# A mixture-of-experts stage with four places for scaled results and nine for gathered rows

## The chip, the cores and the metric

One Trainium2 chip, all 8 cores, each with its own quarter of one of the two sequences. The cores run the same program and exchange nothing. The time is device microseconds of the slowest core; lower is better.

## What is computed

Two layers over x of shape (2, 8192, 1024), in float32. Each layer has a token mixer (gMLP gating and a causal convolution, not touched here) and then 16 SwiGLU experts, of which each token takes two:

```python
x = layer_norm(DEEPNORM_ALPHA * x + mix, ln1_g[l], ln1_b[l])
# grouped_moe: pick the best of 4 groups of 4 experts, then its top-2 experts; gates renormalised
h = jax.nn.silu(einsum('td,edf->tef', t, w_gate)) * einsum('td,edf->tef', t, w_up)
h = h * combine[:, :, None]          # only the two chosen experts carry weight
ffn = einsum('tef,efd->td', h, w_down)
x = layer_norm(DEEPNORM_ALPHA * x + ffn, ln2_g[l], ln2_b[l])
```

## The kernel before

A core has 17 tiles of 128 tokens (one of them a halo). In a layer the mixer runs over them in blocks, writes its result to HBM twice (`x1d` in float32, `x1b` in bfloat16), and computes the routing: for each expert a list of up to 384 token numbers, its slots, in `tcol` (three columns of 128 for an expert, `NJ = 3`). Slots that stay empty have a token number out of bounds, and the indirect transfers leave them out.

Then comes the expert stage, `experts(l)` on each engine, for e = 0 to 15 (in an order that goes round the four groups). Every engine has its own instruction stream, and semaphores tie them:

- GpSimd gathers the 3 x 128 rows of an expert from `x1b` into tiles of `xi_b` (indirect DMAs, L1806), and later adds the expert's results to `x1d` by three indirect DMAs that accumulate (L1819). Both kinds, and the weights that it loads itself with a cast from float32, go through its one DMA queue, q0. Its order for an expert e is: gathers of expert e+2, for e = 10, 11, 12 a weight unit (L1610), then the scatter-adds of e. The gathers of experts 0 and 1 and three weight units come ahead of the loop. A gather for expert e+2 waits for the transposes that have read the same tile two experts before (`p_xg`).
- SyncE loads the other weight units (1 MB each, three per expert, already cast to bfloat16 in the mixer stage and staged in HBM) into 15 slots, each as soon as its slot is free (L1975); this is queue q1.
- TensorE, for each expert: gate and up products (L713, L716, four column groups of 2 x 8 matmuls, 384 columns wide where the expert has over 256 tokens, else 256), the transposes of the next expert's rows (`rows(l, e + 1)`, L701), and the down product (L758 for tiles 0 and 1; L764 for tile 2 or, with at most 256 tokens, one small matmul per half, L768).
- ScalarE: silu of the gate product (L990), the copy of the first transposed tile (L994), and the left half of each output tile, scaled by the gate values, into a place of `yo_b` (L1001). VectorE: the product with up (L1060), the other two transposed tiles (L1482), the right half of each output tile (L1053). Layer 0 has work for the next layer's mixer between its experts too: parameter transposes, bias rows, convolution matrices.

Output tile n = 3e + j goes into place n % NYO of `yo_b`; both engines wait until the scatter-add that last read this place has landed (event `ya`, number n - NYO). Gathered tile n goes into `xi_b[n % 6]`. These tiles are zeroed by VectorE ahead of the first gather (L1472), after which it waits for the gate values' transposes and copies `tcol` (L1476), on which GpSimd waits.

`SHARED` (L67) names events that share one semaphore on an engine; their order on that engine is fixed.

Of the kernel before, what the change touches and what calls it, by code (L numbers as in the profile page):

```python
# [7 lines left out]
BF16 = mybir.dt.bfloat16  # L8
# [5 lines left out]
D = 1024  # L14
# [3 lines left out]
NE = 16  # L18
# [48 lines left out]
for _family, _names in (("setup", "c_eps c_gseg c_ident c_utri g_ident g_pm01 ids pidx pm_ch pm_par pm_pidx pt_par pt_wsp pcol pcopy "  # L67
                                  "wmt ch brow rowf dk halo0 wsp xi0"),
                        ("route", "rx rexp eb cnt gab flag p_route tcol tcol_ p_gate"),
                        ("x32", "p_lg p_x32"), ("ms", "ms0 ms"), ("gn", "gn1 gn"), ("res", "res lv"), ("final", "flv fmean fin fsum fsq flr"), ("xl", "fl"), ("small_", "out"), ("fill", "gseg"), ("l1", "l2"), ("gv", "vv"), ("sq", "gln gr gth sq"), ("p_u", "p_u p_v"), ("st", "st"), ("lv", "lv2"), ("lr", "lr2")):  # L70
    for _name in _names.split():
        SHARED[_name] = _family

# [76 lines left out]
def build_pass(known):  # L150
# [37 lines left out]
    with ExitStack() as es:  # L188
# [109 lines left out]
        xg_b = [R.take((128, 8, CAP), BF16) for _ in range(2)]  # L298
        hT_b = [R.take((128, 4, CAP), BF16) for _ in range(2)]
        sb_b = [R.take((128, CAP), F32) for _ in range(2)]  # L300
        NYO = 6
        yo_b = [R.take((128, D), F32) for _ in range(NYO)]
        xi_b = [R.take((128, D), BF16) for _ in range(6)]
        R = Region(arena, MOE0, AW)
        fxT = R.take((128, 8, TOK), BF16)
        fh = R.take((128, 4, 512), BF16)
# [28 lines left out]
        def trbank(bank):  # L335
            return ps[:, bank, :].bitcast(BF16).rearrange("p (a b) -> p a b", a=8)
# [73 lines left out]
        def tensor_program(pe):  # L410
# [283 lines left out]
            def rows(l, e):  # L694
                for j in range(NJ):
                    bank, was = small("xg", l, e, j)
                    if was:
                        pe.wait_ge(*at(*was))
                    pe.wait_ge(*at("xi", l, e, j))
                    for k in range(8):  # L700
                        ins = pe.transpose(trbank(bank)[:, k, :], xi_b[(3 * e + j) % 6][:, k * 128:(k + 1) * 128], identb[:, :])  # L701
                    ins.then_inc(*on("p_xg", l, e, j))

            def gate_up(l, e, n, kept):
# [337 lines left out]
        def vector_program(dve):  # L1042
# [425 lines left out]
            def experts(l):  # L1468
                for i in range(NT - 3, NT):
                    dve.wait_ge(*at("xbs", l, i))  # L1470
                for q in range(6):
                    ins = dve.memset(xi_b[q], 0.0)  # L1472
                ins.then_inc(*on("xi0", l))
                bank = bankof["tcol", l]
                dve.wait_ge(*at("p_gate", l))
                dve.tensor_copy(out=tcol[:, :], in_=ps[:, bank, 128:128 + NSEG]).then_inc(*on("tcol_", l))  # L1476
                dve.tensor_copy(out=gcol[:, :], in_=ps[:, bank, 0:NSEG]).then_inc(*on("tcol", l))  # L1477

                def xg_out(e):
                    for j in (1, 2):  # L1480
                        dve.wait_ge(*at("p_xg", l, e, j))
                        dve.tensor_copy(out=xg_b[e % 2][:, :, j * 128:(j + 1) * 128], in_=trbank(bankof["xg", l, e, j])).then_inc(  # L1482
                            *on("xg", l, e, j))

                xg_out(0)
                for e in range(NE):
                    if e >= 2:
                        dve.wait_ge(*at("p_y", l, e - 2, 2, 1))
                    for fc in range(4):
                        dve.wait_ge(*at("silu", l, e, fc))  # L1490
                        dve.wait_ge(*at("p_up", l, e, fc))
                        tt(hT_b[e % 2][:, fc, :], sb_b[fc % 2], ps[:, 4 if fc % 2 == 0 else 7, 0:CAP], ALU.mult).then_inc(*on("hT", l, e, fc))
                    if e + 1 < NE:
                        xg_out(e + 1)
                    if l + 1 < DEPTH and e == 6:
                        params_a(l + 1)
                    if l + 1 < DEPTH and e == 8:
                        params_b(l + 1)
                    for j in range(NJ):
                        q = ORDER[e] * NJ + j  # L1500
                        if (3 * e + j) >= NYO:
                            dve.wait_ge(*at("ya", l, 3 * e + j - NYO))
                        dve.wait_ge(*at("p_y", l, e, j, 1))
                        tsc(yo_b[(3 * e + j) % NYO][:, 512:1024], ps[:, bankof["y", l, e, j, 1], :], gcol[:, q:q + 1], None, ALU.mult).then_inc(
                            *on("y", l, e, j, 1))
                    if l + 1 < DEPTH:
                        if e == 4:
                            dve.memset(rowf, 0.0).then_inc(*on("rowf", l + 1))
                        if e == 9:
                            rows_of_bias(l + 1)  # L1510
                        if e == 13:
                            conv_matrices(l + 1, 0)
                            conv_matrices(l + 1, 1)
                        if e == 14:
                            conv_matrices(l + 1, 2)
                            conv_matrices(l + 1, 3)
# [64 lines left out]
        def gpsimd_program(pool):  # L1581
# [218 lines left out]
            def gather(l, e):  # L1800
                for j in range(NJ):
                    n = 3 * e + j
                    q = ORDER[e] * NJ + j
                    if n >= 6:
                        pool.wait_ge(*at("p_xg", l, e - 2, j))
                    pool.indirect_dma_start(  # L1806
                        out=xi_b[n % 6], out_offset=None, in_=x1b, in_offset=bass.IndirectOffsetOnAxis(ap=tcol[:, q:q + 1], axis=0),
                        bounds_check=token_bound, oob_is_err=False).then_inc(*land("xi", n % 6, l, e, j))

            def scatter_add(l, e):  # L1810
                for j in range(NJ):
# [11 lines left out]
            def experts(l):  # L1823
                for i in range(NT - 3, NT):
                    pool.wait_ge(*at("xbs", l, i))
                for i in range(NT - NX, NT):
                    pool.wait_ge(*at("x1s", l, i))
                pool.wait_ge(*at("xi0", l))
                pool.wait_ge(*at("tcol_", l))
                gather(l, 0)  # L1830
                gather(l, 1)
                for u in ((9, 10, 11), (8, 9, 11))[l]:
                    load_unit(l, u)
                for e in range(NE):
                    if e + 2 < NE:
                        gather(l, e + 2)
                    if l + 1 < DEPTH and e == 5:
                        mask_spatial(l + 1)
                    if e in (10, 11, 12):
                        load_unit(l, 35 + e)  # L1840
                    scatter_add(l, e)
                    if l + 1 < DEPTH and e == 13:
                        load_mixer(l + 1, 0)
                        load_mixer(l + 1, 1)
# [261 lines left out]
```

## Time and profile before

| | us |
|---|---|
| median of 3 runs | 1819.22 (1810.25 to 1838.25) |
| the profiled execution | 1816.28 |
| its slowest core, 3, first to last instruction | 1814.7 |
| its fastest core, 6 | 1776.1 |
| TensorE busy on core 3 | 1335.4 (74%) |
| granted TensorE clock, mean of core 3 | 0.840 |

The profile is one execution on core 3. On that core the expert stage of layer 0 lies between about 552 and 900 us, that of layer 1 between 1421 and 1748 us. Busy time is what an instruction takes, without waits; DMA share is the mean busy share of the core's 16 DMA engines; a wait is named by the instruction that waited and the last thing that it waited for. Clock 1.0 is 2.4 GHz, 0.5 is 1.2 GHz, and values between are means over a stretch.

### The profile page before, as it was taken

The page shows a single profiled execution, that of the slowest core. Times are in us where ns is not written, and L with a number is a line of the kernel's source. Part 1 is how long each engine was busy: PE and PEld are TensorE (multiplying, and loading weights), DVE is VectorE, ACT ScalarE, POOL GpSimd, SP SyncE. Part 2 cuts the span into 40 slices and gives each one's busy share as a digit, 9 for nine tenths or more (in the row PEclk, how much of TensorE's full clock was granted, in tenths as well). Part 3 has the DMA queues.
Part 4 walks back from the last instruction along what each step waited for, and adds up shares of the span by engine and source line. Part 5 has one row for each costly group of instructions (what it writes and reads, how often), then busy time and mean ns, then how long its engine had stood idle before and what let it go on. Part 6 is the DMA issues. An engine that isn't in the chain of part 4 may idle for free.

```text
span 1814.7 us, 29518 instructions; the slowest of 8 cores (1776.1 to 1814.7 us)
## 1 busy us (share of the span) xinstructions
PE 1335.4 (74%) x9566; PEld 959.7 (53%) x9566; DVE 832.8 (46%) x1985; ACT 583.3 (32%) x916; POOL 638.6 (35%) x760
## 2 busy tenths in 40 slices
PE   2599999988726769777547988989882575889920
PEld 2487776766514445554246766767652343556510
DVE  3546564444652223344345667556455221333337
ACT  1454443433202222222125543444330121222325
POOL 1432324222524334353224332443243332435323
PEclk9799989988857879798868989899885687999965
DMA  9999999999859999799559999999998899999575
GB/s 188 126 142 138 146 135 125 135 148 136 131 79 177 267 278 258 180 182 191 100 154 114 122 141 137 137 124 123 153 137 143 168 262 270 244 265 177 105 194 224
DMA packets 72357, 301.96 MB, mean 166 GB/s; under 512 B 17790, under 2 KB 19318, under 8 KB 49900
## 3 DMA queue, kind: packets, MB, share of 16 engines
q0 software_dynamic: 39168, 164.11, 64.6%
q1 hardware_dynamic: 32748, 135.29, 25.8%
q8 instruction: 103, 1.69, 0.4%
q14 instruction: 82, 0.67, 0.3%
q10 hardware_dynamic: 256, 0.20, 0.0%
HBM read 352.69 MB, written 154.04 MB: 279 GB/s over the span
## 4 chain that ended last, share of the span: by engine, by line
PE 36%; DMA 28%; DVE 12%; issue 9%; another core or an unknown queue 6%; POOL 4%; ACT 3%; DVEq 1%; SPq 0%; POOLq 0%; ACTq 0%
DMA arena<-x1b,tcol 13%; PE ps L538 6%; PE ps L758 5%; DMA arena<-x 4%; PE ps L713 4%; DMA x1d<-arena,tcol 3%; PE ps L611 3%; PE ps L716 3%; DVE arena L1057 3%; PE ps L488 3%; PE ps L585 3%; PE ps L490 2%; DMA arena<-x1d 2%; DMA x1d<-arena 2%
## 5 line engine op out<-in xcount | busy, mean ns | idle before, releaser
L1819 POOL DMA_INDIRECT x1d<-arena,tcol x96 | 153.4, 1598 | 368.5 <-ACT arena L1001 207.4
L538 PE MATMUL ps<-arena 128*128 128x256 bf16 (+1 forms) x2108 | 236.2, 273 | 4.8 <-issue 3.7
L538 PEld LDWEIGHTS ps<-arena 128*128 128x128 bf16 x2108 | 201.7, 98 | 33.1 <-issue 5.9
L713 PE MATMUL ps<-arena 128*128 128x384 bf16 (+1 forms) x1024 | 166.0, 307 | 29.6 <-DVE arena L1060 18.0
L1060 DVE TENSOR_TENSOR arena<-arena,ps 128x384 bf16<-128x384 f32 x128 | 70.6, 554 | 221.1 <-PE ps L716 177.6
L1590 POOL TENSOR_TENSOR lnr<-lnmv,mhalf 128x1 f32<-128x1 f32 x66 | 82.5, 1250 | 249.2 <-DVE lnmv L1053 216.6
L716 PE MATMUL ps<-arena 128*128 128x384 bf16 (+1 forms) x1024 | 164.1, 304 | 1.1 <-issue 1.1
L585 PE MATMUL ps<-arena 128*128 128x512 bf16 x528 | 132.8, 397 | 14.2 <-DVE arena L1057 12.2
L758 PE MATMUL ps<-arena 128*128 128x512 bf16 x512 | 137.1, 428 | 7.3 <-DVE arena L1060 5.4
L990 ACT ACTIVATE arena<-ps 128x384 f32<-128x384 f32 x128 | 62.9, 491 | 246.9 <-PE ps L713 199.0
L713 PEld LDWEIGHTS ps<-arena 128*128 128x128 bf16 x1024 | 101.0, 100 | 75.7 <-issue 35.1
L701 PE MATMUL ps<-identb,arena 128*128 128x128 bf16 x768 | 67.9, 253 | 95.4 <-DMA arena<-x1b,tcol 91.6
L1057 DVE SCALAR_TENSOR_TENSOR arena<-ps,pcol,arena 128x256 bf16<-128x256 f32 (+4 forms) x140 | 62.2, 466 | 146.3 <-POOL arena L1672 136.1
L716 PEld LDWEIGHTS ps<-arena 128*128 128x128 bf16 x1024 | 102.0, 100 | 42.7 <-issue 3.3
L1806 POOL DMA_INDIRECT arena<-x1b,tcol x96 | 99.4, 1036 | 55.0 <-DVE gcol L1477 29.6
L1053 DVE TENSOR_SCALAR arena<-ps,gcol 128x512 f32<-128x512 f32 x96 | 70.6, 750 | 102.3 <-PE ps L758 69.0
L1001 ACT ACTIVATE arena<-ps,gcol 128x512 f32<-128x512 f32 x96 | 66.0, 687 | 158.9 <-PE ps L758 139.6
L611 PE MATMUL ps<-wr,arena 128*128 128x16 f32 x528 | 92.4, 322 | 29.7 <-ACT arena L896 17.8
L701 PEld LDWEIGHTS ps<-identb,arena 128*128 128x128 bf16 x768 | 57.1, 114 | 106.3 <-issue 104.3
L611 PEld LDWEIGHTS ps<-wr,arena 128*128 128x128 f32 x528 | 91.2, 268 | 35.6 <-issue 35.2
L1057 DVE SCALAR_TENSOR_TENSOR arena<-arena,lnr,lnp 128x1024 f32<-128x1024 f32 x66 | 84.8, 1285 | 42.7 <-POOL lnr L1590 39.9
L1482 DVE COPY arena<-ps 128x1024 bf16<-128x1024 bf16 x64 | 42.6, 688 | 117.1 <-PE ps L701 115.0
(185 smaller groups left out, 2198.0 us busy)
## 6 DMA issues: line engine op xcount, KB each, us to landing
arena<-wst SPq DMA_DIRECT2D x66, 1024.0 KB, 20.9
wst<-w_gate POOLq DMA_DIRECT2D x22, 1024.0 KB, 48.0
wst<-w_up POOLq DMA_DIRECT2D x22, 1024.0 KB, 69.9
wst<-w_down POOLq DMA_DIRECT2D x22, 1024.0 KB, 49.6
x1d<-arena SPq DMA_DIRECT2D x33, 512.0 KB, 40.5
arena<-x1d SPq DMA_DIRECT2D x33, 512.0 KB, 13.7
arena<-w_gate POOLq DMA_DIRECT2D x10, 1024.0 KB, 19.3
arena<-w_up POOLq DMA_DIRECT2D x10, 1024.0 KB, 17.9
```

Source lines behind the costliest of these rows:

```text
L538: ins = pe.matmul(ps[:, bank, q * 256:q * 256 + n], M.Dk[cc][:, k, :], M.hb[b % 2][:, cc, k:k + n], start=k == 0, stop=k == CW - 1)
L585: pe.matmul(ps[:, bank0 + half, :], y[:, k, j * 128:(j + 1) * 128], M.wo[half][:, k, :], start=k == 0, stop=False)
L611: ins = pe.matmul(ps[:, bank, 0:NE], mixbuf[l].x32[:, k, :], wr[:, k, :], start=k == 0, stop=k == 7)
L701: ins = pe.transpose(trbank(bank)[:, k, :], xi_b[(3 * e + j) % 6][:, k * 128:(k + 1) * 128], identb[:, :])
L713: ins = pe.matmul(ps[:, pg, 0:n], Wg[:, k, fc * 128:(fc + 1) * 128], xg[:, k, 0:n], start=k == 0, stop=k == 7)
L716: ins = pe.matmul(ps[:, pu, 0:n], Wu[:, k, fc * 128:(fc + 1) * 128], xg[:, k, 0:n], start=k == 0, stop=k == 7)
L758: ins = pe.matmul(ps[:, bank, :], a, b, start=fc == 0, stop=fc == 3)
L1053: return dve.tensor_scalar(out=out, in0=in0, scalar1=s1, scalar2=None, op0=op0)
L1057: return dve.scalar_tensor_tensor(out=out, in0=in0, scalar=scalar, in1=in1, op0=op0, op1=op1)
L1590: return pool.tensor_tensor(out=out, in0=in_, in1=mhalf[:, 0:k], op=ALU.pow)
L1806: pool.indirect_dma_start(out=xi_b[n % 6], out_offset=None, in_=x1b, in_offset=bass.IndirectOffsetOnAxis(ap=tcol[:, q:q + 1], axis=0), bou ...
L1819: pool.indirect_dma_start(out=x1d, out_offset=bass.IndirectOffsetOnAxis(ap=tcol[:, q:q + 1], axis=0), in_=yo_b[n % NYO], in_offset=None, b ...
```

## The change

`NYO` goes from 6 to 4, the gathered rows get nine tiles (`NXI = 9`), and the gathers of an expert are issued three experts ahead of its scatter-adds instead of two: those of experts 0, 1 and 2 ahead of GpSimd's three weight units, and those of expert e+3 where those of e+2 were. A gather now waits for the transposes three experts before it, which are those of the same expert e as before. Nine tiles are zeroed in place of six. The events `silu`, `y` and `xg` share one semaphore per engine.

```diff
-                        ("x32", "p_lg p_x32"), ...
+                        ("y", "silu y xg"), ("x32", "p_lg p_x32"), ...
-        NYO = 6
+        NYO = 4
+        NXI = 9
         yo_b = [R.take((128, D), F32) for _ in range(NYO)]
-        xi_b = [R.take((128, D), BF16) for _ in range(6)]
+        xi_b = [R.take((128, D), BF16) for _ in range(NXI)]
...
-                        ins = pe.transpose(trbank(bank)[:, k, :], xi_b[(3 * e + j) % 6][:, k * 128:(k + 1) * 128], identb[:, :])
+                        ins = pe.transpose(trbank(bank)[:, k, :], xi_b[(3 * e + j) % NXI][:, k * 128:(k + 1) * 128], identb[:, :])
...
-                for q in range(6):
+                for q in range(NXI):
                     ins = dve.memset(xi_b[q], 0.0)
...
-                    if n >= 6:
-                        pool.wait_ge(*at("p_xg", l, e - 2, j))
+                    if n >= NXI:
+                        pool.wait_ge(*at("p_xg", l, *divmod(n - NXI, NJ)))
                     pool.indirect_dma_start(
-                        out=xi_b[n % 6], ...).then_inc(*land("xi", n % 6, l, e, j))
+                        out=xi_b[n % NXI], ...).then_inc(*land("xi", n % NXI, l, e, j))
...
                 gather(l, 0)
                 gather(l, 1)
+                gather(l, 2)
                 for u in ((9, 10, 11), (8, 9, 11))[l]:
                     load_unit(l, u)
                 for e in range(NE):
-                    if e + 2 < NE:
-                        gather(l, e + 2)
+                    if e + 3 < NE:
+                        gather(l, e + 3)
```

## Rows read from the trace of the kernel before

**Rows 1.** The page's busy times: us, share of the span, instructions.
```profile
PE 1335.4 (74%) x9566; PEld 959.7 (53%) x9566; DVE 832.8 (46%) x1985; ACT 583.3 (32%) x916; POOL 638.6 (35%) x760
```

**Rows 2.** Waits, 550 to 905 us: us in total, times, longest.
```profile
PE ps L701 <- DMA arena<-x1b,tcol: 47.4, 17, 6.6
```

**Rows 3.** Waits, 1420 to 1745 us.
```profile
PE ps L701 <- DMA arena<-x1b,tcol: 44.2, 18, 7.0
```

**Rows 4.** Windows: length, busy us by engine, granted clock, DMA share, GB/s.
```profile
592.00:688.00 96.00, 68.05 (x438) 43.62 (x436) 24.46 (x38) 20.21 (x32) 32.04 (x26) 0.79 0.99 272
...
1462.00:1545.00 83.00, 56.63 (x372) 36.17 (x372) 19.75 (x31) 17.66 (x28) 23.79 (x19) 0.82 0.98 263
...
1641.00:1741.00 100.00, 91.67 (x609) 54.90 (x606) 32.26 (x51) 28.28 (x46) 42.31 (x34) 0.96 0.70 127
```

**Rows 5.** Timeline of TensorE: start, us, work, idle before and releaser.
```profile
635.46 1.01 PE L701 MATMUL ps<-identb,arena 128*128 128x128 bf16 x8 [1.18 <-DMA arena<-x1b,tcol]
636.27 6.17 PE L758 MATMUL ps<-arena 128*128 128x512 bf16 x16
...
656.12 1.01 PE L701 MATMUL ps<-identb,arena 128*128 128x128 bf16 x8 [6.46 <-DMA arena<-x1b,tcol]
...
660.45 1.01 PE L701 MATMUL ps<-identb,arena 128*128 128x128 bf16 x8 [0.59 <-DMA arena<-x1b,tcol]
...
681.91 1.01 PE L701 MATMUL ps<-identb,arena 128*128 128x128 bf16 x8 [0.34 <-DMA arena<-x1b,tcol]
...
740.83 1.01 PE L701 MATMUL ps<-identb,arena 128*128 128x128 bf16 x8 [0.79 <-DMA arena<-x1b,tcol]
...
1468.16 1.01 PE L701 MATMUL ps<-identb,arena 128*128 128x128 bf16 x8 [1.76 <-DMA arena<-x1b,tcol]
...
1489.01 0.61 PE L701 MATMUL ps<-identb,arena 128*128 128x128 bf16 x8 [1.23 <-DMA arena<-x1b,tcol]
```

**Rows 6.** Timeline of GpSimd: its issues of s(2), s(3) and g(7).
```profile
615.77 1.62 POOL L1819 DMA_INDIRECT x1d<-arena,tcol  x1 [14.65 <-DVE arena L1053]
...
641.78 1.62 POOL L1819 DMA_INDIRECT x1d<-arena,tcol  x1 [16.74 <-issue]
...
672.25 1.07 POOL L1806 DMA_INDIRECT arena<-x1b,tcol  x1 [0.27 <-DMA x1d<-arena,tcol]
```

**Rows 7.** DMA queues, 620 to 660 us: packets, MB, share of 16 engines.
```profile
q1 hardware_dynamic: 1144, 8.32, 67.0%
q0 software_dynamic: 1132, 2.70, 33.9%
```

**Rows 8.** DMA queues, 820 to 860 us.
```profile
q0 software_dynamic: 2269, 7.35, 102.3%
```

**Rows 9.** The chain that ended last: start, us, what.
```profile
617.70 29.71 DMA x1d<-arena,tcol
...
796.87 25.35 DMA arena<-x1b,tcol
...
1583.27 17.38 DMA x1d<-arena,tcol
```

**Rows 10.** Timeline of VectorE at the start of layer 1's expert stage.
```profile
1415.64 0.91 DVE L1472 MEMSET arena<- 128x1024 bf16 x1 [0.16 <-issue]
1419.94 0.21 DVE L1476 CAST tcol<-ps 128x48 int32<-128x48 f32 x1 [3.38 <-PE ps L692]
```

**Rows 11.** Timeline of ScalarE: the copies of y(3,2), y(4,2), y(11,2), y(12,2), and layer 1's y(2,2).
```profile
642.59 0.69 ACT L1001 ACTIVATE arena<-ps,gcol 128x512 f32<-128x512 f32 x1 [0.23 <-PE ps L768]
...
667.04 0.69 ACT L1001 ACTIVATE arena<-ps,gcol 128x512 f32<-128x512 f32 x1 [0.23 <-PE ps L768]
...
808.04 0.69 ACT L1001 ACTIVATE arena<-ps,gcol 128x512 f32<-128x512 f32 x1 [1.04 <-PE ps L764]
...
829.09 0.69 ACT L1001 ACTIVATE arena<-ps,gcol 128x512 f32<-128x512 f32 x1 [0.23 <-PE ps L768]
...
1494.03 0.69 ACT L1001 ACTIVATE arena<-ps,gcol 128x512 f32<-128x512 f32 x1 [1.04 <-PE ps L764]
```

More of the change, by code:

```diff
@@ L69 @@
                         ("route", "rx rexp eb cnt gab flag p_route tcol tcol_ p_gate"),
-                        ("x32", "p_lg p_x32"), ("ms", "ms0 ms"), ("gn", "gn1 gn"), ("res", "res lv"), ("final", "flv fmean fin fsum fsq flr"), ("xl", "fl"), ("small_", "out"), ("fill", "gseg"), ("l1", "l2"), ("gv", "vv"), ("sq", "gln gr gth sq"), ("p_u", "p_u p_v"), ("st", "st"), ("lv", "lv2"), ("lr", "lr2")):
+                        ("y", "silu y xg"), ("x32", "p_lg p_x32"), ("ms", "ms0 ms"), ("gn", "gn1 gn"), ("res", "res lv"), ("final", "flv fmean fin fsum fsq flr"), ("xl", "fl"), ("small_", "out"), ("fill", "gseg"), ("l1", "l2"), ("gv", "vv"), ("sq", "gln gr gth sq"), ("p_u", "p_u p_v"), ("st", "st"), ("lv", "lv2"), ("lr", "lr2")):
     for _name in _names.split():
@@ L1803, in gather @@
                     q = ORDER[e] * NJ + j
-                    if n >= 6:
-                        pool.wait_ge(*at("p_xg", l, e - 2, j))
+                    if n >= NXI:
+                        pool.wait_ge(*at("p_xg", l, *divmod(n - NXI, NJ)))
                     pool.indirect_dma_start(
-                        out=xi_b[n % 6], out_offset=None, in_=x1b, in_offset=bass.IndirectOffsetOnAxis(ap=tcol[:, q:q + 1], axis=0),
-                        bounds_check=token_bound, oob_is_err=False).then_inc(*land("xi", n % 6, l, e, j))
+                        out=xi_b[n % NXI], out_offset=None, in_=x1b, in_offset=bass.IndirectOffsetOnAxis(ap=tcol[:, q:q + 1], axis=0),
+                        bounds_check=token_bound, oob_is_err=False).then_inc(*land("xi", n % NXI, l, e, j))
             def scatter_add(l, e):
```

## The prediction

> Names: g(e) is the three gathers of expert e, s(e) its three scatter-adds, y(e,j) the scaled copy of its output tile j (j = 0, 1, 2), P the time from one expert's outputs to the next's. q0 is GpSimd's DMA queue, which carries both; q1 is SyncE's, with the staged weights. All rows are of core 3, and of layer 0 unless said.
>
> **What bounds the kernel now.** The page comes first: TensorE is busy 74% of the span, so it is no bound all along [rows 1]. The diff touches the two expert stages only, about 552 to 900 us and 1421 to 1748 us, so next the waits of these two: TensorE's transposes (L701) wait 47.4 us in layer 0 and 44.2 us in layer 1 for gathered rows [rows 2, 3]. The windows then show where the machine is full: from 592 to 688 us and from 1462 to 1545 us the DMA engines are 98 to 99% busy at 263 to 272 GB/s, with a granted clock of 0.79 to 0.82; the last 100 us of layer 1 have 70% and 0.96 [rows 4].
>
> The view that decides is where gathers land, seen in the transposes that start on them (0.14 us later in the chain, left out here). The third tile of g(4) lands at 635.5, of g(5) at 660.4, of g(6) at 681.9 [rows 5]: 25.0 and 21.5 us apart, in which q0 serves one scatter batch and one gather batch. Was q0 ever empty between them? s(2) was issued from 615.77, before g(4) had landed, and s(3) from 641.78, before g(5) had [rows 6]. So it never was: here a gather waits because q0 needs 21 to 25 us for one expert's traffic, and P equals that. A queue that is busy all the time isn't helped by asking earlier. The queue view says why it is slow: from 620 to 660 us q1 has 1144 packets and q0 1132, but q1 moves 8.32 MB with them and q0 2.70, so that q0 has 33.9% of the engines' time [rows 7]; from 820 to 860 us, alone, it moves 7.35 MB [rows 8].
>
> A rule of the Trainium skill bears on this ("DMA: Bandwidth & Descriptors", section "Queues, rings and completion order"): each DMA engine takes turns between the queue rows that have work, a packet at a time. This case's trace agrees, with 1132 packets beside 1144. By it q0's share in a full stretch doesn't depend on how early a gather is asked for, which speaks against this change.
>
> **The change part by part.**
>
> *Three more tiles are zeroed.* A memset takes 0.91 us: 2.7 us of work for three, some 3 with the gaps between, on VectorE before it copies the token numbers. In layer 1 it stands idle for 3.38 us ahead of that copy, waiting for the gate transposes [rows 10], in layer 0 for longer. Cost nothing, 3 us a layer if this cover were gone.
>
> *g(2) goes ahead of GpSimd's three unit loads, g(3) follows them.* GpSimd needs 1.3 us for a gather, so the loads start 3.9 us later. In layer 1 the third tile of g(2) lands only at 1468.2, behind the loads [rows 5]; this wait, 9.1 us in three parts, goes. Late next is s(0), below.
>
> *Every later gather batch is asked for one expert sooner.* It issues the same instructions at the same place of GpSimd's program, between s(e-1) and s(e), and its wait for the transposes of expert e was over long before. What can go: the 91.6 us of waits less about 10 for g(0), which nothing precedes, and the slow restarts, since 16 down matmuls take 6.17 us after such a wait [rows 5] where they take 3.6 at full clock.
>
> *Four places for scaled results, not six.* y(e,2) is copied only when the second tile of s(e-1) has landed: one expert of cover instead of two. Behind that copy ScalarE has the next expert's silu, and TensorE waits for it after two of four column groups. Two places price it. The second tile of s(2) took 29.71 us, from 617.70 to 647.41 [rows 9]; y(3,2) was copied at 642.59 [rows 11]. A tile of s(3) landed at 672.25, when GpSimd went on [rows 6]; q0 had two such tiles to serve after g(5) landed at 660.4, as it had after g(4) (635.5 to 647.4), so one tile takes 6 us and this was the second. y(4,2) was copied at 667.04 [rows 11]. With four places alone both copies would be 5 us late. And q0 works in the order of issue (the second tile of s(2) at 647.4, then the first of g(5) at 656.1), where g(e+2) now stands ahead of s(e-1) and g(e+1) did before: one gather batch more lies before each scatter. Its second and third tile take 4.3 us [rows 5]; I take 5. So y(3,2) comes at 652.4 and y(4,2) at 677: **10 us later than before**. This is an offset and doesn't add up per expert, as both kernels run at q0's rate there.
>
> The same section of that page says that descriptors are consumed in ring order. The landings above agree.
>
> *How the offset is paid back, layer 0.* Expert 5 no longer waits for g(6) until 681.9, nor does its down product restart slowly: y(5,2) comes at about 688, as before, so -10. Expert 8 loses its waits for g(9), which landed at 740.8 [rows 5], 7.7 us, and 2 us of slow clock; less 3 us of new scatter waits ahead of it, -6.5. Then unit loads of GpSimd stand between g and s. g(13), issued at 796.87 and landed at 822.2 [rows 9], was behind such a load and s(10), so the second tile of s(10) landed about 4 us before it, at 818. y(11,2) was copied at 808.04 [rows 11]; it will be 10 late after having been 6.5 early, +16.5. The wait for g(13) itself (6.6 us) and its restart give back 10: -10. From 822.2 on q0 has another load and two tiles of s(11), 2 MB of landed data at 7.35 MB in 40 us: 10.9 us, so y(12,2) is at 833 where it was at 829.09 [rows 11], +4. Layer 0: 10 - 10 - 6.5 + 16.5 - 10 + 4 = **+4 us**. Bounds: -7 if nothing waits behind a unit load, +16 if the first offset stays.
>
> *Layer 1.* g(3) landed at 1489.0 [rows 5]. With one gather batch more and two scatter tiles behind it (5 + 12), s(1)'s second tile lands at 1506, and y(2,2), copied at 1494.03 [rows 11], is 12 us late. Waits of the same size for g(4) and g(5) at experts 3 and 4 pay it back until about 1545. s(6)'s last tile took 17.38 us from 1583.27 [rows 9], so a few us come up again and go with the waits for g(9) and g(10). From 1641 us on the DMA engines have room [rows 4]. I take **+1 us**, bounds -8 and +12.
>
> Sum: +5 us. The profiled execution took 1816.28 us (span 1814.7), 2.9 below the median of 1819.22. On the median: **1824 us**.
>
> **Rivals.**
>
> *A. Scatters land in time (faster).* Then 81 us of waits go, and some 13 slow restarts of 1.9 us, 25 us: 1713 us; with half of it 1766. For: with q1 empty a scatter tile of 0.5 MB takes 2.7 us [rows 8]. Against: the full stretches hold 57 of the 81 us, and there q0 has no time to spare. It decides if the second tile of a scatter lands within P less 2 us, 10 us at the short experts. 12%.
>
> *B. The new wait runs on outside the full stretches (slower).* Place: y(e,2) of every expert up to the last unit load, 12 in a layer. A scatter of 17.4 us against P of 12 to 17 costs 0 to 5 us each; at 2 us that isn't paid back, 24 x 2 = 48 us: 1867. It decides once the latency stays above P in the stretches between. For: 17.38 us at 1583 [rows 9]. Against: the gather waits that it would replace were there too. 20%.
>
> *C. The change doesn't do what it says.* The rows come no earlier in effect, since q0's rate sets P before and after. That is the forecast, 68%, at -15 to +28 us.
>
> **How the numbers follow.** C's bounds give 1804 to 1847. The range reaches into half of B and the near end of A until 2 in 10 are left out: 1792 to 1858. Within 2%, about what a measurement of this kernel can tell from no change, is 1783 to 1856: C, 0.68. Faster by more: A, 0.12. Slower by more: B, 0.20.
>
> **What would show it.** Right: L701's waits for gathered rows fall from 91.6 below 25 us; L1001 and L1053 get waits for scatter-adds; L713 waits instead of L701; from 592 to 688 us the granted clock stays near 0.8 and both queues have equal packet counts. Wrong: a clock near 1.0 there and no wait on scatters (A), or such waits after 1641 us too (B). A TensorE wait for staged weights would be something no row of mine prices.

## The result, and the profile after

Over 42 executions of each the changed kernel takes 1823.26 us and the kernel before 1815.22; the ratio is **1.0052** (95% interval 1.0035 to 1.0069). That is about 9 us slower; +5 was forecast on a median of three runs. (Some executions of either kernel run with one die at a lower clock and some per cent longer; they are left out of every ratio here.) The profiled pair can't show so little: each is one execution, and the cores of one execution lie 39 us apart before and 31 after. It does show where the waits went.

The page of the changed kernel, of its slowest core (every line number used here is one higher than before: L702 is the old L701): the span, TensorE's gate product, which had shorter waits before, and the two copies of the scaled results.

```profile
span 1812.1 us, 29522 instructions; the slowest of 8 cores (1781.6 to 1812.1 us)
...
L714 PE MATMUL ps<-arena 128*128 128x384 bf16 (+1 forms) x1024 | 178.5, 323 | 119.9 <-DVE arena L1061 104.5
...
L1054 DVE TENSOR_SCALAR arena<-ps,gcol 128x512 f32<-128x512 f32 x96 | 71.4, 750 | 199.6 <-DMA x1d<-arena,tcol 132.1
L1002 ACT ACTIVATE arena<-ps,gcol 128x512 f32<-128x512 f32 x96 | 66.0, 687 | 221.9 <-DMA x1d<-arena,tcol 148.5
```

To set it beside [rows 2, 3], the waits of core 3, over the whole span: who waited for what, us in total, times, longest.

```profile
ACT arena L1002 <- DMA x1d<-arena,tcol: 140.8, 26, 12.5
...
PE ps L714 <- DVE arena L1061: 97.3, 16, 13.7
...
PE ps L702 <- DMA arena<-x1b,tcol: 11.6, 2, 5.9
```

And the one line of the kernel before that belongs with them and was not among the rows above:

```profile
PE ps L713 <- DVE arena L1060: 18.0, 3, 8.4
```

TensorE's waits for gathered rows fell from 91.6 to 11.6 us, and what is left are the two first batches. Its waits ahead of gate products, for a product of VectorE (L1061), rose from 18.0 to 97.3. On core 3 the sum is 109.6 us before and 108.9 after: what one wait lost, the other gained. Core 3 isn't typical in this. As a mean over the eight cores, the same two waits are 88.9 and 18.2 us before and 11.8 and 105.6 after, so the sum rose from 107.1 to 117.5, 10.4 us, close to the 9 us that the kernel lost. VectorE in turn waits on ScalarE and both on a scatter-add. Here is one such stall in ScalarE's timeline, the copies of y(3,0) to y(3,2) and y(4,0) to y(4,2), with the idle time ahead of each:

```profile
632.72 0.69 ACT L1002 ACTIVATE arena<-ps,gcol 128x512 f32<-128x512 f32 x1 [0.93 <-PE ps L759]
645.12 0.69 ACT L1002 ACTIVATE arena<-ps,gcol 128x512 f32<-128x512 f32 x1 [11.72 <-DMA x1d<-arena,tcol]
651.30 0.69 ACT L1002 ACTIVATE arena<-ps,gcol 128x512 f32<-128x512 f32 x1 [5.50 <-DMA x1d<-arena,tcol]
661.71 0.69 ACT L1002 ACTIVATE arena<-ps,gcol 128x512 f32<-128x512 f32 x1 [0.74 <-PE ps L759]
668.63 0.69 ACT L1002 ACTIVATE arena<-ps,gcol 128x512 f32<-128x512 f32 x1 [6.24 <-DMA x1d<-arena,tcol]
674.19 0.69 ACT L1002 ACTIVATE arena<-ps,gcol 128x512 f32<-128x512 f32 x1 [4.87 <-DMA x1d<-arena,tcol]
```

Two of the tiles that such copies wait for are in the chain that ended last, the first of s(2), on which y(3,1) waits, and the second of s(3), on which y(4,2) waits:

```profile
611.70 33.28 DMA x1d<-arena,tcol
...
646.74 27.31 DMA x1d<-arena,tcol
```

The second tile of s(2), on which y(3,2) waits, is issued at 619.36, and the copy comes at 651.30, so it took at most 31.9 us, where it took 29.71 before [rows 9]:

```profile
619.36 1.56 POOL L1820 DMA_INDIRECT x1d<-arena,tcol  x1 [6.05 <-DVE arena L1054]
```

TensorE then stands at the third column group of the next gate product until 653.24:

```profile
653.24 1.87 PE L714 MATMUL ps<-arena 128*128 128x256 bf16 x8 [13.71 <-DVE arena L1061]
```

The windows of core 3, placed like [rows 4] from the stage's start, which comes 7 us earlier in this execution:

```profile
585.00:681.00 96.00, 57.55 (x385) 37.75 (x384) 20.83 (x33) 17.10 (x29) 31.12 (x24) 0.81 0.99 267
...
1461.00:1544.00 83.00, 52.39 (x354) 33.78 (x352) 18.42 (x29) 16.34 (x27) 25.75 (x20) 0.79 1.00 267
...
1640.00:1726.00 86.00, 80.42 (x539) 48.28 (x537) 29.30 (x46) 25.57 (x41) 35.35 (x26) 1.00 0.69 121
```

Clock and DMA share of the full stretches are much as before (0.81 and 0.79; 99 and 100%). So is the way in which the two queues share them, first the changed kernel from 585 to 681 us:

```profile
q1 hardware_dynamic: 2639, 18.53, 61.9%
q0 software_dynamic: 2975, 6.98, 36.4%
```

and the kernel before from 592 to 688 us:

```profile
q1 hardware_dynamic: 2726, 19.48, 64.7%
q0 software_dynamic: 2843, 6.48, 33.3%
```

### The profile page after: what moved, and what is told of

The parts are those of the page before. It is cut to its first block, busy times and chain, and to the rows that moved or that the text cites. A ratio compares the mean times of both kernels' runs of the same rounds, so it can differ in the third digit from the quotient of the medians.

```text
span 1812.1 us, 29522 instructions; the slowest of 8 cores (1781.6 to 1812.1 us)
## 1 busy us (share of the span) xinstructions
PE 1321.9 (73%) x9566; PEld 954.4 (53%) x9566; DVE 837.0 (46%) x1991; ACT 580.0 (32%) x916; POOL 637.9 (35%) x760
## 4 chain that ended last, share of the span: by engine, by line
PE 44%; DMA 21%; DVE 14%; issue 10%; ACT 3%; POOL 3%; another core or an unknown queue 2%; DVEq 1%; SPq 0%; POOLq 0%; ACTq 0%
DMA x1d<-arena,tcol 14%; PE ps L539 6%; PE ps L714 5%; PE ps L717 5%; PE ps L612 4%; PE ps L759 4%; PE ps L489 3%; PE ps L586 3%; PE ps L491 3%; DVE arena L1058 3%; DMA x1b<-arena 3%; PE ps L702 2%; POOL lnr L1591 2%; DMA arena<-x 2%
## 5 line engine op out<-in xcount | busy, mean ns | idle before, releaser
L714 PE MATMUL ps<-arena 128*128 128x384 bf16 (+1 forms) x1024 | 178.5, 323 | 119.9 <-DVE arena L1061 104.5
L539 PEld LDWEIGHTS ps<-arena 128*128 128x128 bf16 x2108 | 201.0, 98 | 28.5 <-issue 2.0
L714 PEld LDWEIGHTS ps<-arena 128*128 128x128 bf16 x1024 | 105.2, 105 | 175.1 <-issue 131.2
L717 PE MATMUL ps<-arena 128*128 128x384 bf16 (+1 forms) x1024 | 175.2, 318 | 2.6 <-issue 2.6
L1061 DVE TENSOR_TENSOR arena<-arena,ps 128x384 bf16<-128x384 f32 x128 | 69.3, 553 | 206.7 <-PE ps L717 185.9
L586 PE MATMUL ps<-arena 128*128 128x512 bf16 x528 | 130.8, 392 | 11.2 <-DVE arena L1058 9.2
L717 PEld LDWEIGHTS ps<-arena 128*128 128x128 bf16 x1024 | 106.9, 104 | 50.9 <-issue 9.3
L759 PE MATMUL ps<-arena 128*128 128x512 bf16 x512 | 119.8, 388 | 5.1 <-DVE arena L1061 4.1
L586 PEld LDWEIGHTS ps<-arena 128*128 128x128 bf16 x528 | 52.6, 100 | 75.4 <-issue 20.5
L1727 POOL DMA_INDIRECT gd<-gab,idxs x66 | 69.8, 1058 | 62.2 <-DVE gab L1061 37.9
L858 ACT ACTIVATE arena<-ps,pcol 128x256 bf16<-128x256 f32 (+1 forms) x68 | 28.1, 465 | 196.4 <-PE ps L539 173.1
```

The lines of the kernel that those rows point to most:

```text
L539: ins = pe.matmul(ps[:, bank, q * 256:q * 256 + n], M.Dk[cc][:, k, :], M.hb[b % 2][:, cc, k:k + n], start=k == 0, stop=k == CW - 1)
L586: pe.matmul(ps[:, bank0 + half, :], y[:, k, j * 128:(j + 1) * 128], M.wo[half][:, k, :], start=k == 0, stop=False)
L714: ins = pe.matmul(ps[:, pg, 0:n], Wg[:, k, fc * 128:(fc + 1) * 128], xg[:, k, 0:n], start=k == 0, stop=k == 7)
L717: ins = pe.matmul(ps[:, pu, 0:n], Wu[:, k, fc * 128:(fc + 1) * 128], xg[:, k, 0:n], start=k == 0, stop=k == 7)
L759: ins = pe.matmul(ps[:, bank, :], a, b, start=fc == 0, stop=fc == 3)
L1727: pool.indirect_dma_start(out=gd[l], out_offset=bass.IndirectOffsetOnAxis(ap=idxs_a[l][:, 2 * b + j, h:h + 1], axis=0), in_=gab_a[l][:, 2 ...
```

## The experiments

"Stage" below is the time from GpSimd's first gather to its last scatter-add of a layer, read from its timeline for each core; its mean over eight cores is 341.4 us (layer 0) and 311.3 us (layer 1) before, 341.2 and 309.0 after. Each is of one profiled execution and scatters: three experiments below change layer 1 alone, and their layer-0 stages are 344.1, 336.6 and 339.0 us, 2 to 5 us away from the kernel that they were made from. For core 3 after, layer 0: 884.92 - 544.14 = 340.8.

```profile
544.14 1.07 POOL L1807 DMA_INDIRECT arena<-x1b,tcol  x1 [14.95 <-DVE gcol L1478]
...
884.92 1.55 POOL L1820 DMA_INDIRECT x1d<-arena,tcol  x1 [0.27 <-issue]
```

### Places without the lead

```diff
-        NYO = 6
+        NYO = 4
```
on the kernel before.

> The kernel before with four places for scaled results, and nothing else: six tiles of gathered rows, gathers two experts ahead. My theory: gathers and scatter-adds share one queue in order, and in the full stretches its rate sets the pace. The copy of an expert's last tile is then about 5 us late at two experts of a layer, but the next gather lands no earlier anyway, so most of it vanishes: ratio to before 1.000 to 1.006. TensorE still waits 80 to 95 us for gathered rows. Rival (places and gathers cost independently): 5 us at a dozen experts of a layer on top of all gather waits, ratio 1.03 or more.

Measured: 0.9978 (0.9956 to 1.0001), a little under the 1.000 to 1.006 expected, and far from the rival's 1.03. Core 3's waits:

```profile
ACT arena L1001 <- DMA x1d<-arena,tcol: 100.6, 27, 7.5
PE ps L713 <- DVE arena L1060: 59.5, 16, 8.4
PE ps L701 <- DMA arena<-x1b,tcol: 46.1, 25, 5.9
```

The larger surprise is in the rows. Gather waits were to stay at 80 to 95 us and halved; the other wait rose by 41.5; the sum is 105.6, again about the 109.6 of before (104.1 and 107.1 as means over the cores). Two places less cost nothing in time. So of the change's two halves this alone isn't the one that made it slower. The copies themselves are late all the same. Here are y(3,2) and y(4,2), with the first gather at 550.21:

```profile
650.27 0.69 ACT L1001 ACTIVATE arena<-ps,gcol 128x512 f32<-128x512 f32 x1 [5.32 <-DMA x1d<-arena,tcol]
...
675.61 0.69 ACT L1001 ACTIVATE arena<-ps,gcol 128x512 f32<-128x512 f32 x1 [4.85 <-DMA x1d<-arena,tcol]
```

Counted from the first gather, which is at 551.36 in the kernel before, they come 8.8 and 9.7 us later than there [rows 11].

### Lead without giving up places

The changed kernel with six places as well. This needs 6 KB a partition more than the kernel before has for the two together. Most of the room comes from the router's scratch tile, in which two of the nine tiles and silu's result, now in bfloat16, are placed:

```diff
-        rsc = sb("rsc", (128, 13 * 96), F32)
+        rsc = sb("rsc", (128, 1408), F32)
-        sb_b = [R.take((128, CAP), F32) for _ in range(2)]
-        NYO = 4
+        sb_b = [rsc[:, q * 192:(q + 1) * 192].bitcast(BF16) for q in range(2)]
+        NYO = 6
-        xi_b = [R.take((128, D), BF16) for _ in range(NXI)]
+        xi_b = [R.take((128, D), BF16) for _ in range(NXI - 2)] + [rsc[:, 384 + q * 512:896 + q * 512].bitcast(BF16) for q in range(2)]
```

> The changed kernel with six places and nine tiles both, so no room is taken from the scaled results (ScalarE's silu result is held in bfloat16 and lies with two of the nine tiles in scratch space of the router, which is free there). My theory: neither wait is left outside the full stretches, inside them the queue still sets the pace, so part of the 81 us comes: ratio to before 0.975 to 0.990, TensorE's waits for gathered rows under 30 us, waits for scatter-adds under 20 us. Rival A (the queue has time to spare, only the lead was short): 0.94 to 0.96. Rival (the queue sets the pace everywhere, and lead is worth nothing): 0.995 to 1.005.

Measured: 0.9960 (0.9929 to 0.9991), stages 332.9 and 306.7 us. Better than the kernel before by 0.4%, far from rival A's 4 to 6%, and short of my 1 to 2.5%. It lies in the range of the last rival, 0.995 to 1.005, by which the queue sets the pace everywhere; the interval leaves a small gain.

```profile
ACT arena L1002 <- DMA x1d<-arena,tcol: 139.5, 35, 7.9
...
PE ps L714 <- DVE arena L1061: 56.1, 15, 8.4
PE ps L702 <- DMA arena<-x1b,tcol: 18.5, 5, 8.6
```

I expected scatter waits under 20 us with six places, and ScalarE has 139.5. With the longer lead the engines seem to run on until the places are used up, six as well as four; no run has more than six. The narrower silu result is no part of the gain: product and silu take 553 and 490 ns, as in the changed kernel (553 and 489).

### Between the two

Five places and eight tiles, in the memory of the kernel before:

```diff
-        NYO = 4
-        NXI = 9
+        NYO = 5
+        NXI = 8
```

> Five places and eight tiles in the same memory; the third gather of an expert waits for a transpose of the next expert. My theory: each scatter has one tile more to land than with four, so the added waits roughly halve: ratio to before 0.993 to 1.002, and scatter waits of ScalarE between those of the changed kernel and none. Rival: the late third gather costs it, 1.005 to 1.02.

Measured: 1.0037 (1.0006 to 1.0067). The added wait did not halve: core 3 has 138.3 us of scatter waits on ScalarE (140.8 with four places). The ratio lies between the two expectations and its interval reaches into both; it says only that one place more doesn't buy back the loss.

### Is it the queue's bytes? Half the scatter-adds

In layer 1 the scatter-adds carry 512 of 1024 columns, into a tensor of their own, so that the output lacks what layer 1's experts add; done on the changed kernel and on the one before.

```diff
+                    w = 512 if l == 1 else D
-                        out=x1d, ..., in_=yo_b[n % NYO], in_offset=None,
+                        out=(x1d if l == 0 else xh), ..., in_=yo_b[n % NYO][:, 0:w], in_offset=None,
```

> The changed kernel, but in layer 1 the scatter-adds carry only the left 512 columns, into a scratch tensor, so the experts' results of layer 1 are left out of the output. Layer 0 is whole. My theory (GpSimd's queue sets the pace, behind the scatters' bytes): layer 1's expert stage, 309 us now, falls to 275 to 295 us, ScalarE's waits for scatter-adds in it fall from about 70 us to under 30, ratio to before 0.985 to 0.995. Rival (the engines' work sets the pace, waits only move): 303 us or more, ratio over 1.0.

> The kernel before with the same halved scatter-adds in layer 1 (results of its experts left out of the output). My theory: layer 1's expert stage, 311 us now, falls by as much as in the changed kernel, to 275 to 295 us, and TensorE's waits for gathered rows in it from 44 us to under 25: ratio 0.983 to 0.993. If the lead of two were the limit and not the queue's rate, the gather waits would stay above 35 us and the stage above 305 us.

Measured: the changed kernel 0.990 (0.9859 to 0.994), its layer-1 stage 283.4 us (was 309.0); the kernel before 283.0 us (was 311.3). For the second I have the stage and no ratio. Waits of core 3 in layer 1, changed kernel first, then the one before (there 44.2 us, [rows 3]):

```profile
ACT arena L1003 <- DMA xh<-arena,tcol: 38.0, 6, 23.2
```

```profile
PE ps L702 <- DMA arena<-x1b,tcol: 20.9, 9, 6.1
```

Both stages fall by about the same, 25.6 and 28.3 us, and to the same length, whatever the places and the lead. One detail missed: ScalarE keeps 38.0 us of waits (under 30 expected), though the other cores that I read have 33.1 and 28.4.

### Or the other queue's? Ten weight loads less

On the kernel before, layer 1; GpSimd's queue is not touched, and the experts of these ten loads compute with other down weights.

```diff
-                sp.dma_start(out=units[s], in_=wst[l][n])...
+                w = 64 if l == 1 and u % 3 == 2 and u >= NU else 4096
+                sp.dma_start(out=units[s][:, 0:w], in_=wst[l][n][:, 0:w])...
```

> The kernel before, but in layer 1 ten of SyncE's 33 weight loads (the down weights from unit 17 on) move 64 columns instead of 4096, so those experts compute with other weights. GpSimd's queue is untouched. My theory (in full stretches the two queues take turns, and SyncE's weights take two thirds of the engines' time from the gathers): TensorE's waits for gathered rows in layer 1 fall from 44 us to under 30, the stage from 311 to 285 to 300 us, ratio 0.988 to 0.996. Rival (GpSimd's queue is slow by itself): gather waits stay at 40 us or more, ratio 0.998 or more.

Measured: 0.983 (0.9792 to 0.9869), the layer-1 stage 278.2 us, a larger fall than the 0.988 to 0.996 and 285 to 300 us that I expected. Core 3's gather waits in layer 1:

```profile
PE ps L701 <- DMA arena<-x1b,tcol: 19.1, 6, 6.1
```

Gathers wait 25 us less though nothing changed in their queue, so that queue isn't slow by itself, and the rival falls. Traffic taken out of either queue shortens the stage. Halving the scatter-adds takes 4096 rows of 2 KB away, 8.4 MB, and the stage falls by 28.3 us (0.30 MB/us); the weight loads are 10 x 1.03 MB, 10.3 MB, and 33.1 us (0.31 MB/us).

That the two rates agree is partly chance. Length times DMA share is the time for which the DMA engines were busy. Core 3's layer-1 stage, from its first gather to its last scatter-add, is before, with half the scatter-adds, and with ten loads less (the last three figures are granted clock, DMA share and GB/s):

```profile
1420.90:1739.90 319.00, 257.20 (x1744) 163.67 (x1744) 91.81 (x144) 81.67 (x129) 127.06 (x102) 0.89 0.88 210
```

```profile
1403.30:1677.00 273.70, 243.23 (x1744) 158.54 (x1744) 91.63 (x144) 82.08 (x129) 127.08 (x101) 0.94 0.85 217
```

```profile
1410.80:1680.30 269.50, 241.09 (x1744) 158.08 (x1744) 91.63 (x144) 82.08 (x129) 127.08 (x101) 0.94 0.91 210
```

As means over the eight cores, the engines are busy for 279 us and idle for 32 before. With ten loads less they are busy for 248 and idle for 30: the 31 us of work taken away come off the stage whole (33 us). With half the scatter-adds they are busy for 236 and idle for 47: of 43 us of work, 28 come off. A megabyte of q0 also costs more engine time than one of q1 (33.9% of 40 us for 2.70 MB, 67.0% for 8.32 [rows 7]: 5.0 and 3.2 us). In both experiments TensorE's granted clock rises too, from 0.89 to 0.94 on core 3, and its busy time falls by 14 to 16 us; what part of the saving that is, no run separates. What the two show together is that the stage follows the time that the sixteen DMA engines need for the traffic of both queues, and not one queue's turn alone.

### Moving the traffic: weights held back

If total traffic is the bound in the first ten experts and the DMA engines have room afterwards, then it may pay to load weights no earlier than needed. SyncE waits for expert e-3's up product before it loads expert e's weights:

```diff
+                if u // 3 - 3 >= 0:
+                    sp.wait_ge(*at("p_up", l, u // 3 - 3, 3))
                 sp.dma_start(out=units[s], in_=wst[l][n]).then_inc(*land("staged", n % 15, l, u))
```

On the changed kernel:

> The changed kernel, with SyncE loading the weights of expert e no sooner than expert e-3's up product is done (it was expert e-5's slot that released them). My theory: in the full stretches the two queues take turns by packets, so weights that are asked for early take time from gathers and scatters; held back, GpSimd's queue gets through a batch faster, scatter waits fall by a third or more and the ratio to before is 0.980 to 0.995. Rival (the DMA engines are full for all work taken together, and the order doesn't matter): 0.998 to 1.005. Rival (weights come late): waits for arena<-wst in TensorE, ratio over 1.01.

Measured: 0.9995 (0.9962 to 1.0027). My 0.980 to 0.995 and the fall of the scatter waits by a third both missed: ScalarE has 137.6 us of them on core 3 (was 140.8). In the changed kernel the hold is worth 0.6% (1.0052 to 0.9995), and the ratio lies in the range of the rival by which order doesn't matter, 0.998 to 1.005. On the kernel before, theory and rival can be told apart:

> The kernel before, with SyncE loading the weights of expert e no sooner than expert e-3's up product is done. Holding back bought the changed kernel about 0.5%. My theory: the same 8 to 15 us here, ratio 0.991 to 0.997, with gather waits down by 10 us or more. Rival (all DMA work taken together is the bound in the first ten experts, its order is worth little): 0.998 to 1.003.

Measured: **0.9918** (0.989 to 0.9947), in my range and outside the rival's 0.998 to 1.003. TensorE's waits for gathered rows on core 3 fell from 91.6 us:

```profile
PE ps L701 <- DMA arena<-x1b,tcol: 64.4, 22, 12.8
```

The queues of core 3 from 592 to 688 us, with the window of the same stretch below:

```profile
q1 hardware_dynamic: 2426, 17.60, 57.3%
q0 software_dynamic: 3408, 7.96, 39.5%
```

```profile
592.00:688.00 96.00, 89.62 (x562) 56.12 (x560) 31.05 (x52) 25.74 (x41) 42.24 (x33) 0.80 0.98 268
```

The DMA engines are as full as before and move as much (268 GB/s), but q0 has 7.96 MB of it where it had 6.48, and TensorE is busy for 89.6 us of 96 where it was for 68.1 [rows 4]. Not all of that is work: the clock is still 0.80. Nor is it all kept: 124 more matmuls are recorded in this window, but the stage of layer 0 ends only 8.2 us sooner as a mean over the cores.

One expert less of holding back:

```diff
-                if u // 3 - 3 >= 0:
-                    sp.wait_ge(*at("p_up", l, u // 3 - 3, 3))
+                if u // 3 - 4 >= 0:
+                    sp.wait_ge(*at("p_up", l, u // 3 - 4, 3))
```

> The kernel before, weights held back by one expert less (expert e-4's up product). If the hold works by moving queue time from the full stretch to later, half the distance gives about half the gain: 0.993 to 0.998. If three came near to late weights and cost some of its gain, four is as good or better: 0.992 or less.

Measured: **0.9868** (0.9836 to 0.9899), stages 325.8 and 299.6 us (333.2 and 301.6 with three). That fits the second expectation: four is better than three. The margin is small: the intervals of 0.9868 and 0.9918 just touch, and two more kernels with a hold of three, below, came to 0.9922 and 0.9906. Late weights were my reason, and it fails: with either hold on the kernel before, TensorE waits for a weight on none of the eight cores. Why four is better stays open; with nine tiles one such wait does appear (below).

### Filling the table

Six places, nine tiles and the hold of three:

> Six places, nine tiles, gathers three ahead, and SyncE's weights held back until expert e-3's up product is done. Alone the first gave 0.996, the hold gave 0.992 to the kernel before. My theory (both are ways to the same queue time, and the lead no longer matters once the queue is less loaded): 0.988 to 0.994, TensorE's waits for gathered rows under 20 us. Rival (effects add): 0.988 or less. Rival (the gathers ahead of the scatters eat the hold's gain, as with four places): 0.996 to 1.000.

Measured: **0.9855** (0.9819 to 0.9891), stages 320.9 and 300.8 us, 1791.29 us against 1816.27: the fastest of all, though its interval and that of the hold of four alone overlap. My 0.988 to 0.994 missed; this is the rival by which the effects add (0.996 times 0.9918 is 0.988), though the interval reaches up to 0.9891. Core 3:

```profile
ACT arena L1002 <- DMA x1d<-arena,tcol: 99.6, 30, 7.3
...
PE ps L714 <- DVE arena L1061: 32.5, 12, 8.4
PE ps L702 <- DMA arena<-x1b,tcol: 18.4, 5, 7.5
...
PE ps L714 <- DMA arena<-wst: 4.9, 1, 4.9
```

Here for the first time TensorE waits for a weight, once on each of seven cores, for 1.3 to 5.7 us. Its waits for gathered rows, 18.4 us, are under 20 as expected. The sum of waits is 55.8 us where it was 109.6.

Four places with the lead of two and the hold of three (the two diffs above together):

> Four places, six tiles, gathers two ahead, hold of three. Together with the kernels already run this fills the table of places, lead and hold. My theory: with the lead of two, four places cost nothing (0.998 before), and that stays so with the hold: 0.988 to 0.994. If four places cost as soon as the pace rises, 0.995 or more.

Measured: 0.9922 (0.9897 to 0.9948), as forecast: with the lead of two, places are free with or without the hold.

And the first part of the change alone, the gathers of expert 2 ahead of GpSimd's weight units, with the hold of three:

```diff
                 gather(l, 1)
+                gather(l, 2)
                 for u in ((9, 10, 11), (8, 9, 11))[l]:
                     load_unit(l, u)
                 for e in range(NE):
-                    if e + 2 < NE:
+                    if 0 < e and e + 2 < NE:
                         gather(l, e + 2)
```

> The kernel before with the hold of three, and the gathers of expert 2 ahead of GpSimd's three unit loads (they wait for expert 0's transposes, which are done by then or within 2 us). This is the first part of the change alone. My theory: the 9 us wait for them in layer 1 goes, a few us of it stay: ratio 0.988 to 0.991, against 0.992 without it. Rival (the three unit loads, later by 4 us, and the queue behind them give it all back): 0.991 to 0.994.

Measured: 0.9906 (0.9875 to 0.9937), inside both expectations and not to be told from 0.9918. Whether this part alone gains is open.

The ratios to the kernel before, side by side:

| | lead of two | lead of three |
|---|---|---|
| six places | 1 | 0.9960 |
| four places | 0.9978 | 1.0052 (the change) |
| six places, hold of three | 0.9918 | 0.9855 |
| four places, hold of three | 0.9922 | 0.9995 |

Read by rows, the longer lead gains 0.4 to 0.6% with six places and loses 0.7% with four, with the hold and without it. Read down a column, four places cost nothing with the lead of two and 0.9 to 1.4% with three. Only the two together lose.

One reading of the traces goes with these ratios. The DMA engines' busy time in the two expert stages together, worked out as above, is nearly the same in all eight kernels, 572 to 583 us as means over the cores, as it should be with the same bytes. What differs is how long they stand idle inside the stages:

| idle us, both stages | lead of two | lead of three |
|---|---|---|
| six places | 70 | 60 |
| four places | 66 | 73 |
| six places, hold of three | 59 | 48 |
| four places, hold of three | 64 | 73 |

With the hold of four on the kernel before it is 48. So neither lead nor hold takes work from the DMA engines. What gains, gains by leaving them idle for less of the stage. These are single executions, and the fit is rough: the change and the change with the hold both have 73 us, at 1.0052 and 0.9995.

## Why the prediction held, and where it didn't

The forecast was no change that can be told (case C), +5 us, and the measured +0.5%, about 9 us, is that, a little more than said. That the forecast 1824 us lies so near the measured 1823.26 is in part luck: it started from a median of 1819.22 where 42 executions give 1815.22, and the term added to it was some 4 us short. Step by step:

- *What bounds it.* Right in its main claim, that lead can't help in a full stretch, but named too narrowly. I laid the pace on q0, its order and its turns with q1. Ten weight loads less on q1 shortened the stage by 33 us, half the scatter-adds on q0 by 28: the bound is the sixteen engines' work for both queues, and how far they are kept at it.
- *Equal packets.* The forecast took 1144 packets to 1132 before as agreeing with the Trainium skill's rule of turns packet by packet ("DMA: Bandwidth & Descriptors", section "Queues, rings and completion order"). Over the longer stretch it is 2726 to 2843 before and 2639 to 2975 after, so q0 has 4 and 13% more; in layer 1, from 1461 to 1544 us after, it is 2295 to 2844. With the hold it is 2426 to 3408. The traces agree with the rule roughly, by such counts alone; that q1 is out of work for part of the time, most of all when held back, would explain the rest, and no run here shows it.
- *Cost of four places.* The step "with four places alone both copies would be 5 us late" was too small: with four places alone they came 8.8 and 9.7 us late. As a price of the kernel it failed the other way, since four places alone cost nothing (0.9978): what ScalarE waited more, TensorE waited less for gathers. Both waits are for the same engines' time and don't add.
- *One gather batch more ahead of each scatter.* Counted from the first gather, y(3,2) came at 651.30 - 544.14 = 107.2 us, before at 642.59 - 551.36 = 91.2: 16 us later, not 10. For y(4,2) it is 674.19 - 544.14 = 130.1 against 115.7: 14.4, not 10. Less the delay of four places alone, 7.1 and 4.7 us are left for the batch, for which 5 was taken. So the size fits, and it was the other term that was short. At y(5,2), where 0 was forecast, it was still 7.5 us later (688.24 - 544.14 against 136.65).
- *Where the offset begins.* The forecast starts it at expert 3 in layer 0. It was there at expert 1. The copies of y(1,2) and y(2,2) are, before:

```profile
592.85 0.69 ACT L1001 ACTIVATE arena<-ps,gcol 128x512 f32<-128x512 f32 x1 [1.04 <-PE ps L764]
...
616.85 0.69 ACT L1001 ACTIVATE arena<-ps,gcol 128x512 f32<-128x512 f32 x1 [1.04 <-PE ps L764]
```

and after, 11.3 and 13.2 us later when counted from the first gather:

```profile
596.88 0.69 ACT L1002 ACTIVATE arena<-ps,gcol 128x512 f32<-128x512 f32 x1 [4.88 <-DMA x1d<-arena,tcol]
...
622.82 0.69 ACT L1002 ACTIVATE arena<-ps,gcol 128x512 f32<-128x512 f32 x1 [4.41 <-DMA x1d<-arena,tcol]
```

  In layer 1 y(2,2), forecast 12 us late, came 9.4 us late (1501.95 - 1419.54 against 1494.03 - 1420.93).
- *Paid back.* Partly right. The stalls for unit loads came where forecast, and smaller: by the copies of y(11,2) at 806.33 and y(12,2) at 822.41 (rows below) the changed kernel is 5.5 and 0.5 us later than before, counted in the same way; 10 and 4 were forecast.

```profile
806.33 0.69 ACT L1002 ACTIVATE arena<-ps,gcol 128x512 f32<-128x512 f32 x1 [3.94 <-DMA x1d<-arena,tcol]
...
822.41 0.69 ACT L1002 ACTIVATE arena<-ps,gcol 128x512 f32<-128x512 f32 x1 [1.94 <-DMA x1d<-arena,tcol]
```

- *The sums.* +4 and +1 us by layer; the mean stages of the profiled pair moved by -0.2 and -2.3 us, less than they scatter between executions, and on core 3 both stages are shorter (343.8 to 340.8 us and 319.0 to 305.1). So the traces don't bear out the sum term by term. The 9 us stand on the timed runs and are not placed in a layer.
- *Zeroed tiles.* Hidden, as said: in layer 1 VectorE still stood idle for 10.97 us ahead of the token numbers.
- *Marks.* Most held: gather waits 11.6 us (below 25), scatter waits where there were none, L714 waiting in L702's place, a clock of 0.81, and after 1640 us no wait on a scatter, which was rival B's mark. Equal packet counts held only roughly (above).
- *Rivals.* B had a point: 43.6 of ScalarE's 140.8 us on core 3 lie outside the two full stretches. But TensorE waits there ahead of gate products for 32.6 us, 14.6 more than before, and no longer for the 24.0 us of gathers, so it is paid back, as the forecast had it. A fell with the run of six places: a longer lead with room for six results gained 0.4%, where A had 4 to 6%. That run doesn't take the places' limit away, though, as ScalarE still waits 139.5 us on scatters in it.

That with six places the lead would do nothing was implied by "a queue that is busy all the time isn't helped by asking earlier". It gains 0.4 to 0.6%. Why it does so with six places and loses with four, when in both the queue serves a gather batch before each scatter, I can argue (six places let the engines run on over it; the DMA engines idle 10 us less with six and 7 more with four) but no run isolates it.

## What to carry to other kernels

When a wait for a DMA is long, first look whether the engines behind it are full: then look at how much work they have and how long they idle, before you look at lead. Buffers may do little but choose which instruction shows the wait, and one core's list of waits can hide what the mean over the cores shows. Two knobs on one queue must be tried as a table: here four places were free, nine tiles were a gain, and together they lost. And where a prefetch runs five experts ahead of its use through a full stretch while a later one has room, asking later is cheap to try: one wait on SyncE gave 1.3%, more than any arrangement of the buffers.

## What the runs showed of the hardware that I had not expected

The sum of TensorE's waits can stay while the list changes: 109.6, 108.9 and 105.6 us on core 3 for three arrangements with quite different waits. It is no measure of the time: with six places and nine tiles it is 74.6 us at 0.9960, with four places and the hold 102.4 us at 0.9922. And loads are not free to come early: the same bytes asked for about an expert later shortened the kernel by 24 us with no byte saved (1.0 to 0.9868), with the DMA engines idle for 48 us of the two stages where they were for 70.
